# Last expert block of a mixture-of-experts layer written out behind its loop, and two adding gathers moved between two plain ones

## Chip, cores and metric

The kernel runs on one core of a Trainium2 chip. The metric is the device time of one execution in microseconds (us); the median of several executions counts. It was 2407.73 us before (three runs, 2403.47 to 2411.98).

## The reference

One layer of a hybrid encoder over 512 tokens of width 2048 in float32. The first half (norm, projections, a short convolution, a state-space branch, gates, an output projection, norm) isn't touched. The second half is an exact top-2 mixture of 16 experts with a residual and a norm:

```
ids, weights = route(xt, w_router, b_router)        # 2 experts of 16 for each token
xb = xpad[buf_tok].reshape(n_blocks, 128, d)        # token copies sorted by expert, in blocks of 128
def expert_block(xblk, e):
    return (silu(xblk @ w_gate[e]) * (xblk @ w_up[e])) @ w_down[e]
yb = lax.map(expert_block, (xb, block_expert)) * buf_w
out = zeros.at[buf_tok].add(yb)
x = layer_norm(ALPHA * x + out, ln2_g, ln2_b)
```

## The kernel before

Every float32 matrix product is done as three products of rounded parts (lines 124 to 126: high by high, low by high, high by low). An expert's weights come as 24 pieces of 1 MB (16 of the gate and up matrices, 8 of the down matrix). SyncE (SP) issues the loads into a ring of 12 slots; ScalarE (ACT, `hi_expert`, L847) writes each piece's high part `mhi`, VectorE (DVE, `lo_expert`, L1199) its low part `mlo`, both in rings of 4, and TensorE (PE) multiplies. A piece takes PE about 2.7 us, a block about 68.4 us.

Blocks 0 to 15 belong to the 16 experts, one each. An expert with more than 128 rows gets further blocks, up to NBLK = 23 in all; the number used, `blocks`, is only known at run time. PE, ACT and DVE each run a loop over blocks 0 to 14 and then a second loop over the block numbers 15 to 22, whose body is skipped where the number is not under `blocks`. For these inputs `blocks` is 16, so the second loop works once and then passes seven times with nothing in it. SP has such a loop too.

`this_block` does pieces 3 to 23 of a block and, between pieces 17 and 18 and between 20 and 21, prepares the rows of the next block: 16 transposes on PE (`rows_transpose`, L2233), their high parts on ACT (L1107), their low parts on DVE (L1784). Before, this is done in the last block too, on the rows of a block that does not exist. POOL (GpSimd) gathers them for it (`gather`, L706, a list of tokens ahead of it by L714). `next_block` does pieces 0 to 2 (PE) or 0 to 3 (ACT, DVE) of the block that follows, and `block_out` (ACT, L1115) copies the finished block out, after which POOL stores it.

Behind the blocks the four tiles of 128 tokens are summed in `xr`. SP loads each tile's residual rows into `xr` (L594), and POOL adds the rows of the token's first expert by an adding gather (`add_rows(t, 0)`, L777: an indirect DMA that adds to `xr[t]`). For tiles 0 and 1 the second expert's rows are fetched by a plain gather into a buffer of their own (`second_rows`, L783), and DVE adds it (`sum_rows`, L1843). For tiles 2 and 3 a second adding gather does it (`add_rows(t, 1)`), issued once the first has landed. A plain gather has to wait until its buffer, a slot of the weight ring, is free; a small operation on POOL (L796) stands behind that wait. Rows of the last block do not go through memory: PE multiplies them into the sums with a matrix of ones and zeros (L2350, L2351) on top of `xr` itself (L2344). DVE then takes statistics (L1863) and scales (L1857), tile after tile: its order is rows of tile 0, low parts of the last block (L1849), rows of tile 1, statistics of tile 0, of tile 1, of tile 2, of tile 3, last scaling. PE starts tile t from 2 on only when tile t-2 has been centred and both its adding gathers have landed. SP stores the end of the output.

Of the kernel before, what the change touches and what calls it, by code (L numbers as in the profile page):

```python
# [67 lines left out]
PB = 24  # L68
NBLK = E + (2 * T - E) // P
NOVER = NBLK - E  # L70
COUNTS = NBLK + 2
RAW = 4
RD = 2
RM = 4
# [54 lines left out]
def build_trunk(nc, x, in_g, in_b, w_in, conv_w, w_out_a, ssm_a_re, ssm_a_im, ssm_log_dt,  # L129
# [3 lines left out]
    with ctx:  # L133
# [473 lines left out]
        def _(pool):  # L607
# [102 lines left out]
            def gather(b):  # L710

                pool.wait_ge(s_xt, 2 * b)
                pool.wait_ge(s_wk, b)
                pool.dma_start(bidx[:], tok_d[b * P:(b + 1) * P, :]).then_inc(s_bix, 16)  # L714
                pool.wait_ge(s_bix, b * 16 + 16)
                if b < E:

                    count = pool.value_load(tab[0:1, COUNTS + b:COUNTS + b + 1], min_val=0, max_val=T)
                    with pool.If(count <= 64):
                        gather_rows(64, bidx)  # L720
                    with pool.If(count > 64):
                        with pool.If(count <= 96):
                            gather_rows(96, bidx)
                        with pool.If(count > 96):
                            gather_rows(P, bidx)
                else:
                    gather_rows(P, bidx)
# [8 lines left out]
            def store(b):  # L736

                pool.wait_ge(s_yb, b * 2 + 3)
                if b >= E:
                    store_rows(b, P)  # L740
                    stored(b)
                    return
                count = pool.value_load(tab[0:1, COUNTS + b:COUNTS + b + 1], min_val=0, max_val=T)
                with pool.If(count <= 64):
                    store_rows(b, 64)
                with pool.If(count > 64):
                    with pool.If(count <= 96):
                        store_rows(b, 96)
                    with pool.If(count > 96):
                        store_rows(b, P)  # L750
                stored(b)
# [11 lines left out]
            pool.wait_ge(s_sct, 16 * 2 * TT)  # L763
            pool.dma_start(bidx[:], tok_d[0:P, :]).then_inc(s_bix, 16)
            pool.wait_ge(s_tab, 1)
            for b in range(E):
                gather(b + 1)
                if b < E - 1:
                    store(b)
            blocks = pool.value_load(tab[0:1, NBLK + 1:NBLK + 2], min_val=E, max_val=NBLK)  # L770
            for b in range(E, NBLK):
                with pool.If(blocks > b):
                    store(b - 1)
                    gather(b + 1)

            def add_rows(t, k, done):
                pool.indirect_dma_start(  # L777
                    out=xr[:, t, :], out_offset=None, in_=yb_d[:, :],
                    in_offset=bass.IndirectOffsetOnAxis(ap=back[:, t, k:k + 1], axis=0),
                    compute_op=ALU.add).then_inc(done, 16)  # L780
# [13 lines left out]
            for t, slot in enumerate((5, 8)):  # L794
                pool.wait_ge(s_lo, lo_count(blocks, slot - RAWM))
                lk.link(pool.tensor_tensor(zeros[:, 0:2 * TT], zeros[:, 0:2 * TT], zeros[:, 2 * TT:4 * TT], ALU.add))  # L796
                second_rows(t)
            for t in range(2, TT):
                pool.wait_ge(s_xr[t], 16)
                add_rows(t, 0, s_ya[t])  # L800
            for t in range(2, TT):
                pool.wait_ge(s_ya[t], 16)
                add_rows(t, 1, s_yr[t])
# [7 lines left out]
        def _(act):  # L811
# [298 lines left out]
            def block_out(b):  # L1110
                act.wait_ge(s_used, b * PB + (Q_MOE + 24))
                act.wait_ge(s_ybf, b + 1)
                act.wait_ge(s_wk, b + 1)
                for half in range(2):
                    act.activation(ybl[:, halves[half]].rearrange("p (c n) -> p c n", c=2),  # L1115
                                   ex[:, 2 * half:2 * half + 2, :], ACT.Copy, scale=wslot[:, 0:1]).then_inc(s_yb, 1)
# [3 lines left out]
                act.activation(h_hi[:, 4 * c:4 * c + 4, :],  # L1120
                               dn[:, 2 + c, :].rearrange("p (k n) -> p k n", k=4), ACT.Copy).then_inc(s_hh, 1)

            def this_block(b):
                for i in range(RM, PB):
                    hi_expert(b, i)
                    if i == 8:
                        act.wait_ge(s_bix, b * 16 + 16)
                        act.wait_ge(s_yb, b * 2 + 1)
                        act.activation(wslot[:], bidx[:, 1:2].bitcast(F32), ACT.Copy).then_inc(s_wk, 1)
                    if i == 11:  # L1130
                        act.wait_ge(s_used, b * PB + (Q_MOE + 8))
                        for c in range(2):
                            act.activation(hid[:, c * 512:(c + 1) * 512], dn[:, c, :], ACT.Silu)\
                               .then_inc(s_sil, 1)
                    if i == 16:
                        hidden_hi(b, 0)
                    if i == 18:
                        hidden_hi(b, 1)
                    if i == 21:
                        block_rows_hi(b + 1, 0)  # L1140
                    if i == 23:
                        block_rows_hi(b + 1, 1)

            def next_block(b):
                for i in range(PB, PB + RM):
                    hi_expert(b, i)
# [6 lines left out]
                next_block(b)  # L1153
                block_out(b)
            blocks = act.value_load(tab[0:1, NBLK + 1:NBLK + 2], min_val=E, max_val=NBLK)
            with act.Fori(E - 1, NBLK) as b:
                with act.If(b < blocks):
                    this_block(b)
                    with act.If(b < blocks - 1):
                        next_block(b)  # L1160
                        block_out(b)


            act.wait_ge(s_lo, lo_count(blocks, -1))
# [21 lines left out]
        def _(dve):  # L1186
# [586 lines left out]
            lk.go(dve.tensor_copy(tab[:, COUNTS:COUNTS + E], cnt))  # L1773
            lk.go(dve.memset(tab[:, COUNTS + E:COUNTS + NBLK], P))
            lk.go(dve.tensor_copy(tab[:, 0:E], eio[:, 0, :]))
            lk.go(dve.tensor_copy(tab[:, E:NBLK + 1], R[:, 23, 0, 0:NOVER + 1]))
            lk.wait()
            ts(tab[:, NBLK + 1:NBLK + 2], inc[:, E - 1:E], float(E), None, ALU.add).then_inc(s_tab, 1)
# [15 lines left out]
                tt(h_lo[:, 4 * c:4 * c + 4, :], dn[:, 2 + c, :].rearrange("p (k n) -> p k n", k=4),  # L1794
                   h_hi[:, 4 * c:4 * c + 4, :].bitcast(F32), ALU.subtract).then_inc(s_hl, 1)

            def this_block(b):
                for i in range(RM, PB):
                    lo_expert(b, i)
                    if i == 16:  # L1800
                        dve.wait_ge(s_up0, b + 1)
                        hidden(b, 0)
                        hidden_lo(b, 0)
                        dve.wait_ge(s_used, b * PB + (Q_MOE + 16))
                        hidden(b, 1)
                    if i == 18:
                        hidden_lo(b, 1)
                    if i == 21:
                        block_rows_lo(b + 1, 0)
                    if i == 23:  # L1810
                        block_rows_lo(b + 1, 1)

            def next_block(b):
                for i in range(PB, PB + RM):
                    lo_expert(b, i)
# [14 lines left out]
                this_block(b)  # L1830
                next_block(b)
            blocks = dve.value_load(tab[0:1, NBLK + 1:NBLK + 2], min_val=E, max_val=NBLK)
            with dve.Fori(E - 1, NBLK) as b:
                with dve.If(b < blocks):
                    this_block(b)
                    with dve.If(b < blocks - 1):
                        next_block(b)


            def sum_rows(t):  # L1840
# [43 lines left out]
        def _(pe):  # L1884
# [388 lines left out]
                                   mhi[:, i % RM, cs], mlo[:, i % RM, cs], k == 0, k == KF - 1)  # L2273
                mm.then_inc(s_used, 1)

            def this_block(b):
                gate_up_piece(b, 3)
                pe.wait_ge(s_xl, b * 4 + 4)
                for i in range(4, 13):
                    gate_up_piece(b, i)  # L2280
                for i in range(13, 16):
                    piece_ready(b, i)
                    mm = gate_up(i, (0,))
                mm.then_inc(s_up0, 1)
                gate_up(13, (1,)).then_inc(s_used, 1)
                hidden_transpose(b, 0)
                gate_up(14, (1,)).then_inc(s_used, 1)
                gate_up(15, (1,)).then_inc(s_used, 1)
                pe.wait_ge(s_hl, b * 2 + 1)
                pe.wait_ge(s_yb, b * 2 + 1)  # L2290
                down_piece(b, 16)
                hidden_transpose(b, 1)
                down_piece(b, 17)
                pe.wait_ge(s_sil, b * 2 + 2)
                rows_transpose(b + 1, 0)
                down_piece(b, 18)
                down_piece(b, 19)
                pe.wait_ge(s_hl, b * 2 + 2)
                down_piece(b, 20)
                rows_transpose(b + 1, 1)  # L2300
                for i in range(21, PB):
                    down_piece(b, i)

            def next_block(b):
                pe.wait_ge(s_xl, b * 4 + 6)
                for i in range(PB, PB + 3):
                    gate_up_piece(b, i)
# [15 lines left out]
                next_block(b)  # L2323
            pe.wait_ge(s_tab, 1)
            blocks = pe.value_load(tab[0:1, NBLK + 1:NBLK + 2], min_val=E, max_val=NBLK)
            with pe.Fori(E - 1, NBLK) as b:
                with pe.If(b < blocks):
                    this_block(b)
                    with pe.If(b < blocks - 1):
                        next_block(b)  # L2330

            pe.wait_ge(s_xl, blocks * 4 + 4)
            pe.wait_ge(s_exp, 2)
            for t in range(TT):
                banks = (dn, ex)[t % 2]
# [41 lines left out]
```

## Time and profile before

| what | value |
|---|---|
| median of the runs | 2407.73 us |
| the profiled execution's own time | 2407.42 us |
| its span, first to last instruction | 2405.7 us |
| PE busy, share of the span | 2342.0 us, 97% |
| DVE / ACT busy | 68% / 51% |
| mean granted TensorE clock | 0.991 of full |

The profiled execution lies 0.3 us under the median, and 1.7 us of it lie outside the span. The last block ends on PE at about 2364.5 us; the 41 us behind it are the sums and the norm.

### The profile page before, as it was taken

How to read it: one execution, taken by the hardware profiler on the slowest of the kernel's cores; microseconds unless marked ns; L12 is line 12 of the kernel's file. 1: busy time of each engine (PE TensorE's matmuls, PEld its weight loads, DVE VectorE, ACT ScalarE, POOL GpSimd, SP SyncE). 2: the span in 40 equal slices, each digit the busy share in tenths (PEclk: the TensorE clock that was granted, in tenths of full speed). 3: DMA queues.
4: the chain of work that ended last, by engine and by line, in shares of the span. 5: the costliest groups of instructions: out<-in, count | busy, mean ns of one | idle time of the engine just before them, and what ended most of it. 6: DMA issues, size and time to landing. Idle time of an engine off the chain costs nothing.

```text
span 2405.7 us, 29439 instructions
## 1 busy us (share of the span) xinstructions
PE 2342.0 (97%) x11240; PEld 1937.0 (81%) x11240; DVE 1626.6 (68%) x1427; ACT 1238.2 (51%) x965; POOL 139.3 (6%) x204
## 2 busy tenths in 40 slices
PE   6999999999999999999969999999999999999997
PEld 5888888888888888888857888888888888888884
DVE  7766734823333225465667888888888888888887
ACT  4222223122122232333446787777777887777773
POOL 0000110110000010110001000000000000000012
PEclk9999999999999999999989999999999999999998
DMA  8553753758623445576649999999999999999999
GB/s 260 187 140 106 157 125 109 187 155 282 219 89 104 133 155 171 178 258 208 199 177 339 408 407 419 412 383 379 385 389 383 382 395 394 385 384 385 393 397 220
DMA packets 204508, 651.63 MB, mean 271 GB/s; under 512 B 25340, under 2 KB 115668, under 8 KB 145588
## 3 DMA queue, kind: packets, MB, share of 16 engines
q1 hardware_dynamic: 181156, 562.15, 63.9%
q0 software_dynamic: 13568, 63.29, 9.7%
q10 hardware_dynamic: 9712, 25.19, 2.9%
q8 instruction: 50, 0.82, 0.1%
q14 instruction: 22, 0.18, 0.0%
HBM read 593.46 MB, written 60.26 MB: 272 GB/s over the span
## 4 chain that ended last, share of the span: by engine, by line
PE 93%; DVE 3%; DMA 2%; ACT 1%; issue 0%; SPq 0%; POOL 0%; DVEq 0%; ACTq 0%
PE dn L1902 12%; PE dn L1903 12%; PE dn L1904 12%; PE dn L124 11%; PE dn L126 11%; PE dn L125 11%; PE ex L124 5%; PE ex L126 5%; PE ex L125 5%; PE ex L1903 1%; PE ex L1902 1%; PE ex L1904 1%; PE dn L2233 1%; DMA raw<-in_w_up 1%; DMA xr<-yb_d,back 1%; PE ex L2028 1%
## 5 line engine op out<-in xcount | busy, mean ns | idle before, releaser
L1199 DVE TENSOR_TENSOR mlo<-raw,mhi 128x2048 fp32r<-128x2048 f32 x380 | 855.1, 2288 | 106.1 <-ACT mhi L847 105.7
L847 ACT ACTIVATE mhi<-raw 128x2048 fp32r<-128x2048 f32 x384 | 724.1, 1915 | 130.8 <-PE dn L126 88.0
L1194 DVE TENSOR_TENSOR wlo<-raw,whi 128x2048 fp32r<-128x2048 f32 x120 | 275.0, 2292 | 544.0 <-ACT whi L841 543.8
L841 ACT ACTIVATE whi<-raw 128x2048 fp32r<-128x2048 f32 x120 | 229.9, 1916 | 742.0 <-PE dn L1904 606.2
L124 PE MATMUL dn<-mhi,xg_hi 128*128 128x512 f32 x1024 | 401.4, 392 | 7.4 <-DVE xg_lo L1784 4.8
L1902 PE MATMUL dn<-xT_hi,whi 128*128 128x512 f32 x1024 | 401.1, 392 | 0.0
L126 PE MATMUL dn<-mlo,xg_hi 128*128 128x512 f32 x1024 | 399.4, 390 | 0.0
L125 PE MATMUL dn<-mhi,xg_lo 128*128 128x512 f32 x1024 | 399.2, 390 | 0.0
L1904 PE MATMUL dn<-xT_hi,wlo 128*128 128x512 f32 x1024 | 399.0, 390 | 0.0
L1903 PE MATMUL dn<-xT_lo,whi 128*128 128x512 f32 x1024 | 398.9, 390 | 0.0
L124 PEld LDWEIGHTS dn<-mhi,xg_hi 128*128 128x128 f32 x1024 | 192.8, 188 | 48.1 <-DVE xg_lo L1784 5.2
L126 PEld LDWEIGHTS dn<-mlo,xg_hi 128*128 128x128 f32 x1024 | 192.6, 188 | 40.4
L1902 PEld LDWEIGHTS dn<-xT_hi,whi 128*128 128x128 f32 x1024 | 192.6, 188 | 40.2 <-issue 0.4
L1904 PEld LDWEIGHTS dn<-xT_hi,wlo 128*128 128x128 f32 x1024 | 192.5, 188 | 40.1
L125 PEld LDWEIGHTS dn<-mhi,xg_lo 128*128 128x128 f32 x1024 | 192.8, 188 | 39.7
L1903 PEld LDWEIGHTS dn<-xT_lo,whi 128*128 128x128 f32 x1024 | 192.6, 188 | 39.1
L124 PE MATMUL ex<-mhi,h_hi 128*128 128x512 f32 x512 | 204.3, 399 | 0.0
L126 PE MATMUL ex<-mlo,h_hi 128*128 128x512 f32 x512 | 200.3, 391 | 0.0
L125 PE MATMUL ex<-mhi,h_lo 128*128 128x512 f32 x512 | 199.3, 389 | 0.0
L124 PEld LDWEIGHTS ex<-mhi,h_hi 128*128 128x128 f32 x512 | 96.5, 188 | 20.7 <-DVE mlo L1199 0.3
L126 PEld LDWEIGHTS ex<-mlo,h_hi 128*128 128x128 f32 x512 | 96.1, 188 | 20.8
L125 PEld LDWEIGHTS ex<-mhi,h_lo 128*128 128x128 f32 x512 | 96.3, 188 | 18.9
(408 smaller groups left out, 2398.7 us busy)
## 6 DMA issues: line engine op xcount, KB each, us to landing
raw<-in_w_gate SPq DMA_DIRECT2D x128, 1024.0 KB, 9.9
raw<-in_w_up SPq DMA_DIRECT2D x128, 1024.0 KB, 7.7
raw<-in_w_down SPq DMA_DIRECT2D x128, 1024.0 KB, 10.1
raw<-in_w_in SPq DMA_DIRECT2D x64, 1024.0 KB, 5.8
raw<-in_w_o SPq DMA_DIRECT2D x32, 1024.0 KB, 5.4
yb_d<-zrow SPq DMA_DIRECT2D x16, 1024.0 KB, 9.9
raw<-in_w_glu SPq DMA_DIRECT2D x16, 1024.0 KB, 5.4
sg_d<-sgst ACTq DMA_DIRECT2D x32, 256.0 KB, 2.1
```

The lines of the kernel that those rows point to most:

```text
L124: pe.matmul(o, lhsT=x_hi, rhs=w_hi, start=first, stop=False)
L125: pe.matmul(o, lhsT=x_lo, rhs=w_hi, start=False, stop=False)
L126: return pe.matmul(o, lhsT=x_hi, rhs=w_lo, start=False, stop=last)
L841: act.activation(whi[:, s % RD, :], raw[:, s, :], ACT.Copy).then_inc(s_hi, 1)
L847: act.activation(mhi[:, i % RM, :], expert_raw(i % RAWM), ACT.Copy).then_inc(s_hi, 1)
L1194: tt(wlo[:, s % RD, :], raw[:, s, :], whi[:, s % RD, :].bitcast(F32), ALU.subtract).then_inc(s_lo, 1)
L1199: tt(mlo[:, i % RM, :], expert_raw(i % RAWM), mhi[:, i % RM, :].bitcast(F32), ALU.subtract)\
L1902: pe.matmul(o, lhsT=w, rhs=r_, start=first, stop=False)
L1903: pe.matmul(o, lhsT=w, rhs=rl, start=False, stop=False)
L1904: return pe.matmul(o, lhsT=wl, rhs=r_, start=False, stop=last)
L2028: mm = pe.matmul(place(g, r)[:, 1:], lhsT=W[rows, c, g, 1:, :].rearrange("p d h -> p (d h)"), rhs=S[rows, c, g, 0:NCH - 1], start=False, s ...
L2233: mm = pe.transpose(dn[:, 2 * half + k // 4, (k % 4) * P:(k % 4 + 1) * P], by_pair[:, 4 * half + k // 2, k % 2, :], ident[:])
```

## The change

There are two edits. First, PE, ACT and DVE now read `last` = `blocks` - 1 from the table as well, run the second loop over 15 to 21 with the condition `b < last`, and do the last block behind it as code of its own, without the rows of a next block (`follows=False`). POOL gathers rows for a block above 15 only if that block is used. Second, POOL issues the first adding gathers of tiles 2 and 3 right behind the plain gather of tile 0, ahead of the wait for the plain gather of tile 1's buffer. SP's program is unchanged.

```diff
-COUNTS = NBLK + 2
+COUNTS = NBLK + 3
@@ POOL
-            for b in range(E):
+            for b in range(E - 1):
                 gather(b + 1)
-                if b < E - 1:
-                    store(b)
+                store(b)
             for b in range(E, NBLK):
                 with pool.If(blocks > b):
+                    gather(b)
                     store(b - 1)
-                    gather(b + 1)
             for t, slot in enumerate((5, 8)):
                 pool.wait_ge(s_lo, lo_count(blocks, slot - RAWM))
                 lk.link(pool.tensor_tensor(zeros[:, 0:2 * TT], zeros[:, 0:2 * TT], zeros[:, 2 * TT:4 * TT], ALU.add))
                 second_rows(t)
-            for t in range(2, TT):
-                pool.wait_ge(s_xr[t], 16)
-                add_rows(t, 0, s_ya[t])
+                if t == 0:
+                    for t_ in range(2, TT):
+                        pool.wait_ge(s_xr[t_], 16)
+                        add_rows(t_, 0, s_ya[t_])
@@ PE (ACT and DVE alike)
-            def this_block(b):
+            def this_block(b, follows=True):
...
-                rows_transpose(b + 1, 0)
+                if follows:
+                    rows_transpose(b + 1, 0)
...
-            with pe.Fori(E - 1, NBLK) as b:
-                with pe.If(b < blocks):
+            last = pe.value_load(tab[0:1, NBLK + 2:NBLK + 3], min_val=E - 1, max_val=NBLK - 1)
+            with pe.Fori(E - 1, NBLK - 1) as b:
+                with pe.If(b < last):
                     this_block(b)
-                    with pe.If(b < blocks - 1):
-                        next_block(b)
-
-            pe.wait_ge(s_xl, blocks * 4 + 4)
+                    next_block(b)
+            this_block(last, False)
@@ DVE, where the table is built
+            lk.go(ts(tab[:, NBLK + 2:NBLK + 3], inc[:, E - 1:E], float(E - 1), None, ALU.add))
```

How the order moves, first on PE between the loop over blocks 0 to 14 and the second loop. The TENSOR_LOAD rows read `blocks`, and `last`, into a register; the MATMUL rows behind are the start of the second loop's body. Before:

```order
L126 MATMUL dn<-mlo,xg_hi 128x512
L2321 REGISTER_ALU
L2321 COMPARE_AND_BRANCH
L2325 TENSOR_LOAD tab
L2325 ISA x2
L2326 UNCONDITIONAL_BRANCH
L2327 COMPARE_AND_BRANCH
```

Of the change:

```order
L126 MATMUL dn<-mlo,xg_hi 128x512
L2326 REGISTER_ALU
L2326 COMPARE_AND_BRANCH
L2330 TENSOR_LOAD tab
L2330 ISA x2
L2331 TENSOR_LOAD tab
L2331 ISA x2
L2332 UNCONDITIONAL_BRANCH
L2333 COMPARE_AND_BRANCH
```

One more value is read here, and the comparison in the last row now skips the body in all its seven passes.

Next, PE at the end of the second loop: the loop's own counting and branch, and what follows. Before, L2344 (the sums of tile 0) follows, behind one register operation:

```order
L2329 UNCONDITIONAL_BRANCH
L2326 REGISTER_ALU
L2326 COMPARE_AND_BRANCH
L2332 ISA
L2344 MATMUL dn<-xr,ident 128x512 x4
```

Of the change, where L124 is the first product of the last block's piece 3:

```order
L2333 UNCONDITIONAL_BRANCH
L2332 REGISTER_ALU
L2332 COMPARE_AND_BRANCH
L2252 ISA
L124 MATMUL dn<-mhi,xg_hi 128x512
```

So the seven empty passes have moved from behind the last block to the place ahead of its piece 3; behind the last block's final product the sums of tile 0 (now L2349) follow at once. ACT and DVE have the same rows in the same places.

Last, POOL behind the blocks: adding gathers into xr, plain gathers into yg. Before:

```order
L777 DMA xr<-yb_d,back 128x2048 x2
L795 ISA
L796 TENSOR_TENSOR zeros<-zeros 128x8
L783 DMA yg_0_139<-yb_d,back 128x2048
L795 REGISTER_ALU
L796 TENSOR_TENSOR zeros<-zeros 128x8
L783 DMA yg_1_140<-yb_d,back 128x2048
L777 DMA xr<-yb_d,back 128x2048 x4
L788 DMA out<-xr 128x2048 x3
```

Of the change:

```order
L776 DMA xr<-yb_d,back 128x2048 x2
L794 ISA
L795 TENSOR_TENSOR zeros<-zeros 128x8
L782 DMA yg_0_139<-yb_d,back 128x2048
L776 DMA xr<-yb_d,back 128x2048 x2
L794 REGISTER_ALU
L795 TENSOR_TENSOR zeros<-zeros 128x8
L782 DMA yg_1_140<-yb_d,back 128x2048
L776 DMA xr<-yb_d,back 128x2048 x2
L787 DMA out<-xr 128x2048 x3
```

Two adding gathers now stand ahead of the plain gather of tile 1 in POOL's order and in its DMA queue.

## Rows read from the trace of the kernel before

**Rows 1.** The page: engines' busy time, an instruction queue, low parts, the token lists.

```profile
PE 2342.0 (97%) x11240; PEld 1937.0 (81%) x11240; DVE 1626.6 (68%) x1427; ACT 1238.2 (51%) x965; POOL 139.3 (6%) x204
...
q8 instruction: 50, 0.82, 0.1%
...
L1199 DVE TENSOR_TENSOR mlo<-raw,mhi 128x2048 fp32r<-128x2048 f32 x380 | 855.1, 2288 | 106.1 <-ACT mhi L847 105.7
...
bidx<-tok_d POOLq DMA_DIRECT2D x17, 1.0 KB, 5.4
```

**Rows 2.** Chain that ended last, piece by piece: start us, us, what.

```profile
2286.90 0.95 PE dn L2233 x8
...
2354.09 14.94 DMA xr<-yb_d,back
...
2369.29 10.12 DMA xr<-yb_d,back
```

**Rows 3.** Timeline of PE: start, us; in brackets the idle time before and its releaser.

```profile
2304.05 0.39 PE L124 MATMUL dn<-mhi,xg_hi 128*128 128x512 f32 x1
...
2366.27 3.67 PE L2344 MATMUL dn<-xr,ident 128*128 128x512 f32 x8 [1.78 <-issue]
...
2371.64 3.60 PE L2344 MATMUL ex<-xr,ident 128*128 128x512 f32 x8
...
2379.54 5.37 PE L2344 MATMUL dn<-xr,ident 128*128 128x512 f32 x8 [2.46 <-DMA xr<-yb_d,back]
```

**Rows 4.** Timeline of ACT, ahead of the last block and behind it.

```profile
2299.91 3.71 ACT L847 ACTIVATE mhi<-raw 128x2048 fp32r<-128x2048 f32 x2
...
2360.91 0.63 ACT L1166 ACTIVATE ohf<-ohT 128x512 fp32r<-128x512 bf16 x1 [3.51 <-issue]
```

**Rows 5.** Timeline of DVE behind the last block.

```profile
2367.89 2.28 DVE L1843 TENSOR_TENSOR xr<-xr,yg 128x2048 f32<-128x2048 f32 x1
2371.90 2.49 DVE L1863 BATCH_NORM_STATS2 bst<-dn 128x6 f32<-128x512 f32 x4 [1.73 <-PE dn L2351]
...
2378.03 2.48 DVE L1863 BATCH_NORM_STATS2 bst<-ex 128x6 f32<-128x512 f32 x4
...
2386.79 2.49 DVE L1863 BATCH_NORM_STATS2 bst<-dn 128x6 f32<-128x512 f32 x4 [2.58 <-PE dn L2351]
```

**Rows 6.** Timeline of POOL: token lists, gathers of block rows, gathers of the sums.

```profile
2243.82 0.56 POOL L714 DMA_DIRECT2D bidx<-tok_d  x1 [3.19 <-ACT wslot L1129]
2250.62 1.15 POOL L706 DMA_INDIRECT xg<-x_d,bidx  x1 [6.25 <-issue]
...
2312.24 0.55 POOL L714 DMA_DIRECT2D bidx<-tok_d  x1 [1.98 <-ACT wslot L1129]
2317.93 2.32 POOL L706 DMA_INDIRECT xg<-x_d,bidx  x1 [5.14 <-DMA bidx<-tok_d]
...
2345.62 0.99 POOL L783 DMA_INDIRECT yg<-yb_d,back  x1 [0.27 <-POOL zeros L796]
...
2350.37 2.18 POOL L796 TENSOR_TENSOR zeros<-zeros 128x8 int32<-128x8 int32 x1 [3.76 <-DVE mlo L1199]
2352.82 0.96 POOL L783 DMA_INDIRECT yg<-yb_d,back  x1 [0.27 <-POOL zeros L796]
...
2357.63 1.93 POOL L777 DMA_INDIRECT xr<-yb_d,back  x1 [0.30 <-issue]
```

**Rows 7.** Timeline of SP: loads of the residual rows.

```profile
2328.14 5.19 SPq L594 DMA_DIRECT2D xr<-x_d  x4
```

**Rows 8.** DMA issues at 2328.1, 2352.8 and 2357.6 us: KB each, us to landing.

```profile
xr<-x_d SPq DMA_DIRECT2D x1, 1024.0 KB, 8.3
...
yg<-yb_d,back POOLq DMA_INDIRECT x1, 10.4
...
xr<-yb_d,back POOLq DMA_INDIRECT x1, 16.3
```

**Rows 9.** A stretch by windows: length, engines' busy time, clock, DMA share, GB/s.

```profile
2304.34:2328.14 23.80, 23.80 (x107) 19.71 (x106) 20.43 (x10) 18.13 (x12) 2.97 (x3) 1.00 1.01 419
```

More of the change, by code:

```diff
@@ L1138, in this_block @@
                         hidden_hi(b, 1)
-                    if i == 21:
+                    if i == 21 and follows:
                         block_rows_hi(b + 1, 0)
-                    if i == 23:
+                    if i == 23 and follows:
                         block_rows_hi(b + 1, 1)
@@ L1155, in _ @@
             blocks = act.value_load(tab[0:1, NBLK + 1:NBLK + 2], min_val=E, max_val=NBLK)
-            with act.Fori(E - 1, NBLK) as b:
-                with act.If(b < blocks):
+            last = act.value_load(tab[0:1, NBLK + 2:NBLK + 3], min_val=E - 1, max_val=NBLK - 1)
+            with act.Fori(E - 1, NBLK - 1) as b:
+                with act.If(b < last):
                     this_block(b)
-                    with act.If(b < blocks - 1):
-                        next_block(b)
-                        block_out(b)
+                    next_block(b)
+                    block_out(b)
+            this_block(last, False)
             act.wait_ge(s_lo, lo_count(blocks, -1))
@@ L1795, in hidden_lo, with this_block @@
                    h_hi[:, 4 * c:4 * c + 4, :].bitcast(F32), ALU.subtract).then_inc(s_hl, 1)
-            def this_block(b):
+            def this_block(b, follows=True):
                 for i in range(RM, PB):
@@ L1807, in this_block @@
                         hidden_lo(b, 1)
-                    if i == 21:
+                    if i == 21 and follows:
                         block_rows_lo(b + 1, 0)
-                    if i == 23:
+                    if i == 23 and follows:
                         block_rows_lo(b + 1, 1)
@@ L1832, in _ @@
             blocks = dve.value_load(tab[0:1, NBLK + 1:NBLK + 2], min_val=E, max_val=NBLK)
-            with dve.Fori(E - 1, NBLK) as b:
-                with dve.If(b < blocks):
+            last = dve.value_load(tab[0:1, NBLK + 2:NBLK + 3], min_val=E - 1, max_val=NBLK - 1)
+            with dve.Fori(E - 1, NBLK - 1) as b:
+                with dve.If(b < last):
                     this_block(b)
-                    with dve.If(b < blocks - 1):
-                        next_block(b)
+                    next_block(b)
+            this_block(last, False)
             def sum_rows(t):
@@ L2274, in down_piece, with this_block @@
                 mm.then_inc(s_used, 1)
-            def this_block(b):
+            def this_block(b, follows=True):
                 gate_up_piece(b, 3)
@@ L2299, in this_block @@
                 down_piece(b, 20)
-                rows_transpose(b + 1, 1)
+                if follows:
+                    rows_transpose(b + 1, 1)
                 for i in range(21, PB):
@@ L2325, in _ @@
             blocks = pe.value_load(tab[0:1, NBLK + 1:NBLK + 2], min_val=E, max_val=NBLK)
-            with pe.Fori(E - 1, NBLK) as b:
-                with pe.If(b < blocks):
+            last = pe.value_load(tab[0:1, NBLK + 2:NBLK + 3], min_val=E - 1, max_val=NBLK - 1)
+            with pe.Fori(E - 1, NBLK - 1) as b:
+                with pe.If(b < last):
                     this_block(b)
-                    with pe.If(b < blocks - 1):
-                        next_block(b)
-            pe.wait_ge(s_xl, blocks * 4 + 4)
+                    next_block(b)
+            this_block(last, False)
             pe.wait_ge(s_exp, 2)
```

## The prediction

> **What bounds the kernel now.** I read the page first: PE is busy 97% of the span [rows 1], so nearly everywhere a change counts only if it makes PE wait or do less. Then the chain that ended last, piece by piece. Up to the last block it is PE's products, with the transposes of the next rows among them, 0.95 us for eight [rows 2]. Behind the last block it leaves PE: it runs through the first adding gather of tile 2 (issued 2354.09, landed 14.94 us later), the second one (2369.29, 10.12 us), the sums of tile 2 on PE (2379.54), and from 2386.79 DVE's norm to the end [rows 2, 3, 5]. Third, the timelines of the engines there: DVE takes a tile's statistics every 6.13 us (2371.90 to 2378.03) and is idle only 2.58 us, ahead of tile 2 [rows 5]. From tile 2 on it has no pause, so the kernel ends 18.9 us after tile 2's statistics begin (2405.7 - 2386.79), and what delays tile 0 by up to 2.6 us costs nothing.
>
> Last, the DMA. The residual rows of tile 0 land at 2336.4 (2328.14 + 8.3), tile 3's first adding gather at 2373.9 (2357.63 + 16.3) [rows 6 to 8]. Between these, 37.5 us, land seven plain transfers of 1 MB (residual rows of tiles 1 to 3, gain, bias, two plain gathers) and four adding gathers. At 419 GB/s, the rate of full queues [rows 9], a plain one takes 2.5 us, seven take 17.5; that leaves 5.0 us for each adding one, and the two of tiles 2 and 3 do land 4.9 us apart (2369.0, 2373.9) [rows 2, 6, 8]. So there the DMA engines are full, and transfers of POOL's queue land in the order of issue.
>
> **The change, part by part.**
>
> *Ahead of the last block: seven empty passes and a second load of a value.* The price of the passes is read behind the last block, where they stand now: PE idles 1.78 us and ACT 3.51, released by nothing the profile shows [rows 3, 4]. On PE that is what was left after its queue ran dry. One load of a value was hidden ahead of the last block (piece 3 starts at 2304.05 with no idle time in its row) [rows 3], but once the passes use up the queue's cover both loads count. Bound of a load: from token list to gather POOL takes 6.80 us with a load and its branches between (2243.82 to 2250.62) and 5.69 without (2312.24 to 2317.93) [rows 6], so between 0 and 1.1 us. I take half, as part of the 1.1 is branches: two loads 1.1. PE then waits 1.8 + 1.1 = 2.9 us ahead of piece 3, 4.0 at most. Is something else later? ACT starts piece 4's high part at 2299.91 [rows 4]; with 3.5 + 1.1 more it starts at 2304.5, takes 1.86 [rows 4], DVE's low part 2.29 [rows 1]: ready 2308.7. PE wants it at 2304.05 + 2.9 + 2.7 = 2309.7, so 1.0 us is left. If PE's own gap were nothing, this cover is gone and PE would wait 1.9 us for piece 4 instead. So the end is between 1.9 and 4.0; I take 2.9. All later work of the block, and each load and gather that waits for a piece, shifts by it.
>
> The Trainium skill (Runtime: NRT & Kernel Launch, Instruction fetch mechanics) puts a register's load from memory at about 200 ns; by it the two loads would be 0.4 in place of 1.1 and the sum 0.7 us lower. No row here shows a load alone.
>
> *In the last block: 16 transposes less.* Two groups of 0.95 us on PE [rows 2]: -1.9. ACT's and DVE's parts for them lie beside PE's work: nothing. The block ends on PE at 2364.5 (2366.27 - 1.78) [rows 3] + 2.9 - 1.9 = 2365.5.
>
> *Behind the last block: the passes are gone.* Tile 0's sums on PE start at 2365.5 instead of 2366.27. It is not on the chain today.
>
> *POOL's gather for block 16 is gone* (its list at 2312.24, the gather at 2317.93 [rows 6]): 1 MB less in a full queue, 2.5 us.
>
> *SP.* Its program stays, but it waits for the shifted pieces. Tile 0's residual rows are issued at 2331.0 and land at 2336.4 + 2.9 - 2.5 = 2336.8.
>
> *The moved gathers.* The plain gather of tile 0 goes out at 2345.62 + 2.9 = 2348.5, the two adding ones at 2349.8 and, after the 3.5 us that POOL took between them (2354.09 to 2357.63), at 2353.3, free at 2355.5; then the small operation, 2.2 us, and the plain gather of tile 1 at about 2358.0, 5.2 us later than 2352.82 [rows 2, 6]. What is late next is this plain gather. The same eleven transfers take the same 37.5 us, and it is the last of them: it lands at 2336.8 + 37.5 = 2374.3, where it landed at 2363.2 (2352.82 + 10.4) [rows 6, 8]. If nothing were ahead of it, it would land at 2358.0 + 10.4 = 2368.4; that is the other end. I take 2374.3, since transfers land in order in the rows. Queued behind it on DVE is everything: adding tile 1's rows starts at 2374.5 instead of 2367.89, and tile 0's statistics, which stand behind it in DVE's order, at 2376.8 instead of 2371.90 [rows 5]: +4.9. Less the idle 2.6: +2.3. PE, meanwhile, idles some 5 us before tile 1. After 2.5 us of idling its eight L2344 took 5.37 us in place of 3.60 to 3.67, and a tile's sums 7.25 us (2379.54 to 2386.79) [rows 3, 5]. So tile 1's sums end at 2376.8 + 7.25 = 2384.0, where DVE is ready at 2376.8 + 6.13 = 2382.9: +1.1. The second adding gathers land at about 2379 and 2384 and no longer decide.
>
> *Sum.* +2.3 + 1.1 = +3.4 us. The profiled execution was 2407.42, so 2410.8; the median of the runs is 0.3 above it: **2411.1 us**, 0.14% over before.
>
> **The rivals.**
>
> *A, the forecast:* the plain gather of tile 1 becomes the wait.
>
> *B: it isn't held up.* If plain rows pass the adding ones on other DMA engines, it lands near 2368.4. Then DVE adds tile 1's rows when the last block's low parts are done (2367.89 + 1.0 = 2368.9), tile 0's statistics start at 2371.2, those of tile 2 at 2371.2 + 2 x 6.13 = 2383.5, since tile 2's gathers have landed by 2375 (2349.8 + 14.9 + 10.1): -3.3 us, 2404.4. For it: the chain's one pause is removed. Against it: the full 37.5 us. With no cost at the passes (they would have to lie wholly under the queue, against 1.78 us) it would be -6.2, still under 0.3%.
>
> *C, the other side: the jump itself stalls.* Today the passes skip a body that has just run. Of the change they skip one that has not run, to code behind it. If the target has to be fetched first, PE waits one fetch through full DMA queues. A transfer of 1 KB takes 5.4 us from issue to landing, and the instruction queue moves 16 KB at a time (0.82 MB in 50) [rows 1]. So +5.4 at least, 2416.5. It decides from 3.8 us of stall on. Against it: entering the second loop today costs PE nothing [rows 3], so code some way ahead is already there.
>
> The Trainium skill has the rule for this case (Runtime: NRT & Kernel Launch, Instruction fetch mechanics): a taken branch whose target lies outside the window of pages held makes the engine wait for a fetch. By that rule the time would be C's; the trace neither shows such a stall nor excludes it, as no branch in it leads to code not yet run at such a distance.
>
> *D:* ACT's passes are slower than read, and piece 4 is late: within A's range.
>
> **Chances and range.** A 0.62 (own range 2406 to 2416), B 0.22, C 0.12, others 0.04. About 0.3%, 7.2 us, is what a measurement of this kernel can tell from no change (its three runs lie 8.5 us apart). Faster by that needs under 2400.5, beyond B: 0.03. Slower needs over 2415.0: C and the top of A, 0.18. Within: 0.79. The range takes in most of B and the low end of C: 2402.5 to 2418.
>
> **What would show it.** In the changed trace: PE idle ahead of the last block's piece 3 (2.9 us; 1.9 to 4.0); no transposes in the last block; tile 0's sums on PE right behind it; the plain gather of tile 1 issued near 2358 and landing near 2374, with DVE waiting for it; no wait of PE for an adding gather of tile 2. I am wrong if that gather lands before 2370 (B), or if an engine stands more than 4 us ahead of the last block (C).

## The result and the profile after

The median of the changed kernel is 2418.66 us (7 runs, 2417.97 to 2419.92) against 2407.29 us before (7 runs, 2403.47 to 2411.98): ratio 1.0049, interval 1.0039 to 1.0058, or 11.4 us slower. The forecast was 3.4 us slower; 2418.66 lies above the range given. Where the time went is read in the profiled execution, whose span is 2416.3 us.

The page first, the rows that answer to [rows 1]: PE does 16 matrix operations less, and the instruction queue moved two packets of 16 KB more.

```profile
PE 2340.9 (97%) x11224; PEld 1935.2 (80%) x11224; DVE 1624.4 (67%) x1424; ACT 1236.0 (51%) x961; POOL 141.9 (6%) x202
...
q8 instruction: 52, 0.85, 0.1%
```

The timeline of PE (start, us; in brackets the idle time before and its releaser), which answers to [rows 3]: the last product ahead of the boundary, the first one of the last block's piece 3, the sums of tiles 0 to 2.

```profile
2301.62 0.39 PE L126 MATMUL dn<-mlo,xg_hi 128*128 128x512 f32 x1
2311.25 0.79 PE L124 MATMUL dn<-mhi,xg_hi 128*128 128x512 f32 x1 [9.25 <-issue]
...
2372.00 3.59 PE L2349 MATMUL dn<-xr,ident 128*128 128x512 f32 x8
...
2383.77 5.74 PE L2349 MATMUL ex<-xr,ident 128*128 128x512 f32 x8 [6.35 <-DVE xr L1846]
...
2391.20 3.59 PE L2349 MATMUL dn<-xr,ident 128*128 128x512 f32 x8
```

At the boundary PE idles 9.25 us, and nothing that the profile shows releases it. Behind the block the sums of tile 0 follow without idle time, as the change says. The stretch by windows (length, busy time and count of PE, PEld, DVE, ACT, POOL, granted clock, DMA share, GB/s) shows what the gap leaves behind:

```profile
2301.80:2311.20 9.40, 0.20 (x1) 0.00 (x0) 6.70 (x3) 3.58 (x2) 0.10 (x1) 0.72 1.01 390
2311.20:2316.30 5.10, 5.05 (x12) 4.03 (x13) 0.00 (x0) 0.00 (x0) 0.00 (x0) 0.51 0.66 262
2316.30:2320.00 3.70, 3.70 (x18) 3.04 (x17) 1.45 (x1) 2.56 (x2) 0.00 (x0) 1.00 0.00 0
```

After the idle stretch the granted clock is 0.51, the 1.2 GHz level, for 5.1 us and 12 products; at 1.00 a product starts every 0.23 us, so twelve take 2.7: another 2.4 us. In the third row the DMA engines stand still: DVE takes no piece out of the weight ring from 2308.5 to 2318.55, so no slot comes free to load into. The boundary costs 9.25 + 2.4 = 11.7 us.

The instruction queue q8 moved one packet of 16 KB in the half microsecond from 2303.5, which the row below shows (packets, MB, share), a second one from 2309.0 and a third from 2315.0. Before, it moved none between 2296 and 2322. (A queue q14 moves single packets of 8 KB, here at 2299.5, ahead of the gap; the kernel e2 below, whose PE gap is short and has no packet of q8, has one like it, so it is not what makes the gap long. "Instruction packet" means q8 from here on.)

```profile
q8 instruction: 1, 0.02, 11.8%
```

ACT and DVE at the boundary and behind the block, the timelines that answer to [rows 4, 5]:

```profile
2299.87 5.51 ACT L847 ACTIVATE mhi<-raw 128x2048 fp32r<-128x2048 f32 x3 [2.06 <-PE dn L126]
```

```profile
2301.82 6.70 DVE L1200 TENSOR_TENSOR mlo<-raw,mhi 128x2048 fp32r<-128x2048 f32 x3 [3.69 <-ACT mhi L847]
...
2381.33 2.29 DVE L1846 TENSOR_TENSOR xr<-xr,yg 128x2048 f32<-128x2048 f32 x1 [5.68 <-DMA yg<-yb_d,back]
2383.54 2.48 DVE L1866 BATCH_NORM_STATS2 bst<-dn 128x6 f32<-128x512 f32 x4
...
2391.40 2.49 DVE L1866 BATCH_NORM_STATS2 bst<-ex 128x6 f32<-128x512 f32 x4 [1.67 <-PE ex L2356]
...
2397.52 2.48 DVE L1866 BATCH_NORM_STATS2 bst<-dn 128x6 f32<-128x512 f32 x4
```

At its own passes ACT idled 2.06 us and no more, and DVE's three low parts were ready at 2308.5, while PE still stood. Behind the block DVE waits 5.68 us for the plain gather of tile 1, the sums of tile 1 add 1.67, and tile 2 follows without a pause. The chain that ended last has that gather as its one DMA there (start, us), where before it had the adding gathers of tile 2 [rows 2]:

```profile
2362.49 18.75 DMA yg<-yb_d,back
2381.33 2.30 DVE xr L1846
2383.77 5.74 PE ex L2349 x8
```

The bill: 9.25 (gap) + 2.4 (half clock) - 1.9 (16 transposes) + 3.1 (behind the block: 2416.3 - 2372.0 = 44.3 us against 2405.7 - 2364.5 = 41.2) = +12.8 us. The span grew by 10.6, since this execution reached the boundary 2.2 us earlier (last product ahead of it ends 2302.0, before 2304.2), which is program that the change leaves as it was; the medians say 11.4.

### The profile page after: what moved, and what is told of

The parts are those of the page before. It is cut to its first block, busy times and chain, and to the rows that moved or that the text cites. A ratio compares the mean times of both kernels' runs of the same rounds, so it can differ in the third digit from the quotient of the medians.

```text
span 2416.3 us, 29380 instructions
## 1 busy us (share of the span) xinstructions
PE 2340.9 (97%) x11224; PEld 1935.2 (80%) x11224; DVE 1624.4 (67%) x1424; ACT 1236.0 (51%) x961; POOL 141.9 (6%) x202
## 4 chain that ended last, share of the span: by engine, by line
PE 92%; DVE 3%; DMA 2%; ACT 1%; issue 1%; POOL 0%; SPq 0%; ACTq 0%; DVEq 0%
PE dn L1905 12%; PE dn L1907 12%; PE dn L1906 12%; PE dn L124 11%; PE dn L126 11%; PE dn L125 11%; PE ex L124 5%; PE ex L126 5%; PE ex L125 5%; PE ex L1907 1%; PE ex L1906 1%; PE ex L1905 1%; PE dn L2236 1%; DMA raw<-in_w_up 1%; DMA yg<-yb_d,back 1%
## 5 line engine op out<-in xcount | busy, mean ns | idle before, releaser
L124 PE MATMUL dn<-mhi,xg_hi 128*128 128x512 f32 x1024 | 402.2, 393 | 15.4 <-issue 9.2
L124 PEld LDWEIGHTS dn<-mhi,xg_hi 128*128 128x128 f32 x1024 | 193.2, 189 | 56.3 <-issue 9.7
L124 PE MATMUL ex<-mhi,h_hi 128*128 128x512 f32 x512 | 204.2, 399 | 0.0
L124 PEld LDWEIGHTS ex<-mhi,h_hi 128*128 128x128 f32 x512 | 96.5, 188 | 20.8
```

The lines of the kernel that those rows point to most:

```text
L124: pe.matmul(o, lhsT=x_hi, rhs=w_hi, start=first, stop=False)
```

## The experiments

Each ratio is to the kernel before on the same chip, whose median there was 2407.29 us for the change, 2403.05 for e1 to e4, 2406.76 for the four with one loop, 2407.0 for the last two. It is estimated from all the runs of both kernels and can differ from the quotient of the two medians by some parts in ten thousand. Boundary and tail are read in one profiled execution of each kernel. "Boundary" is PE's idle time ahead of piece 3 plus what half-clock products behind it cost over 0.23 us each; "tail" is from the start of tile 0's sums on PE to the end of the span (but from the end of the last block's products, where PE idles between them).

| kernel | median us | ratio (interval) | boundary us | tail us |
|---|---|---|---|---|
| the change | 2418.66 | 1.0049 (1.0039 to 1.0058) | 9.25 + 2.4 | 44.3 |
| e1_one_jump | 2412.22 | 1.0036 (1.0024 to 1.0048) | 3.63 + 1.7 | 44.4 |
| e2_short_body | 2410.59 | 1.0030 (1.0020 to 1.0040) | 2.87 + 3.0 | 44.6 |
| e3_old_gathers | 2416.51 | 1.0058 (1.0045 to 1.0072) | 10.13 + 1.4 | 43.5 |
| e4_gathers_only | 2406.63 | 1.0012 (1.0003 to 1.0021) | as before | 42.4 |
| e5_one_loop | 2409.13 | 1.0008 (0.9999 to 1.0017) | 0 | 44.7 |
| e6_one_loop_old_gathers | 2407.11 | 1.0002 (0.9993 to 1.0011) | 0 | 44.0 |
| e8_one_loop_sp | 2406.66 | 1.0004 (0.9995 to 1.0013) | 0 | 42.2 |
| e9_one_loop_sp_new | 2407.55 | 1.0002 (0.9993 to 1.0011) | 0 | 42.9 |
| e7_two_passes | 2417.15 | 1.0040 (1.0026 to 1.0054) | 5.49 + 1.5 | 43.6 |
| e10_half_body | 2412.35 | 1.0025 (1.0015 to 1.0035) | 3.14 + 2.9 | 44.5 |

**One jump in place of seven passes.** PE goes round the whole second loop at once:

```diff
-            with pe.Fori(E - 1, NBLK - 1) as b:
-                with pe.If(b < last):
+            with pe.If(last > E - 1):
+                with pe.Fori(E - 1, NBLK - 1) as b:
+                    with pe.If(b < last):
```

> The changed kernel with one edit, on TensorE alone: the second loop stands inside one more condition (last > 15), so that TensorE jumps over the whole of it once instead of going through it seven times. The changed kernel takes 2418.7 us, with a gap of 9.25 us ahead of the last block's piece 3 and some 2.4 us of half clock behind it. Theory 1, fetch: the jump lands in code that is not loaded, and TensorE waits for it; a single jump lands there too, so a gap of 6 us or more stays and the time is 2415 to 2419. Theory 2, passes: seven empty passes cost more than was read behind the last block; with one the gap is under 2 us, the half clock goes too, and the time is 2407 to 2409.

```profile
2305.86 0.49 PE L124 MATMUL dn<-mhi,xg_hi 128*128 128x512 f32 x1 [3.63 <-issue]
```

That row is PE's timeline of this kernel. One jump in place of seven passes takes 5.6 us off the gap, and still leaves 3.63: neither theory had that value. Instruction packets show at 2303.0, 2308.5 and 2315.0, as in the change, so seven passes are not needed to bring them.

**Seven passes over a short body.** PE's loop body is cut to one piece, so that the code behind is near. It leaves out the work of further blocks, of which these inputs have none.

```diff
                 with pe.If(b < last):
-                    this_block(b)
-                    next_block(b)
+                    gate_up_piece(b, 3)
```

> The changed kernel with one edit, on TensorE alone: the body of the second loop, which never runs for these inputs, is cut to one piece of 12 products, so the seven empty passes stay but skip 12 products instead of some 300. The kernel no longer computes further blocks, which these inputs don't have. Theory 1, fetch: the target lies near and is loaded; the gap of 9.25 us shrinks to 3 us or less, the half clock goes, 2407 to 2410. Theory 2, passes: seven passes stay, so does the gap, 2417 to 2420.

PE's timeline, then the windows of this kernel:

```profile
2302.18 0.79 PE L124 MATMUL dn<-mhi,xg_hi 128*128 128x512 f32 x1 [2.87 <-DVE mlo L1200]
```

```profile
2299.30:2302.15 2.85, 0.01 (x1) 0.00 (x0) 2.85 (x2) 2.85 (x2) 0.00 (x0) 0.88 1.00 388
2302.15:2308.40 6.25, 6.22 (x15) 4.87 (x16) 3.68 (x2) 1.25 (x2) 0.10 (x1) 0.51 1.03 412
2308.40:2312.00 3.60, 3.60 (x18) 2.96 (x17) 2.29 (x1) 2.42 (x2) 0.00 (x0) 1.00 0.82 312
```

With the same seven passes and two value loads, PE idles 2.87 us, 6.4 less than in the change, and no instruction packet shows before 2319.0. So the distance of the target makes most of the gap, and the packets come with it. (The releaser named is the event that came last by the records; it is a low part that piece 3 does not need.) The windows show what the forecast left out: after only 2.9 us of idling the granted clock is 0.51 for 6.25 us, and 14 products cost 3.0 us extra. The passes alone are worth 5.9 us, not 2.9.

**The two edits apart.** The change without its second edit, and the kernel before with the second edit alone:

```diff
                 second_rows(t)
-                if t == 0:
-                    for t_ in range(2, TT):
-                        pool.wait_ge(s_xr[t_], 16)
-                        add_rows(t_, 0, s_ya[t_])
+            for t in range(2, TT):
+                pool.wait_ge(s_xr[t], 16)
+                add_rows(t, 0, s_ya[t])
```

> The changed kernel with its second edit undone: the first adding gathers of tiles 2 and 3 go out behind the plain gather of tile 1 again. Theory 1 (the plain gather of tile 1 is held up by the adding ones ahead of it): VectorE no longer waits 5.7 us for it, tile 0's statistics come 5 us earlier, tile 2 waits for its second adding gather as before; from the end of the last block on TensorE to the end of the span 41 us instead of 44.1, so 2415 to 2416 us. Theory 2 (the order doesn't matter, the tail is longer for another reason): 2418 to 2419.5.

> The kernel before with the change's second edit alone: the adding gathers moved, everything else as it was. Before is 2407.3 us. Theory 1 (the plain gather is held up): slower by 2 to 4 us, 2409 to 2411. Theory 2 (the moved gathers end the wait of tile 2 and cost nothing): faster by 1 to 3 us, 2404 to 2406.

PE's timeline of the first, DVE's of the second:

```profile
2310.46 0.79 PE L124 MATMUL dn<-mhi,xg_hi 128*128 128x512 f32 x1 [10.13 <-issue]
...
2387.06 1.19 PE L2348 MATMUL dn<-xr,ident 128*128 128x512 f32 x1 [5.39 <-DMA xr<-yb_d,back]
```

```profile
2367.29 2.29 DVE L1844 TENSOR_TENSOR xr<-xr,yg 128x2048 f32<-128x2048 f32 x1 [4.28 <-DMA yg<-yb_d,back]
```

The written-out block alone costs the whole loss (1.0058). The gathers' new order costs 1.2 parts in a thousand by itself and, in the traces, 0.8 us of tail beside the other edit, which the ratios (1.0049 with it, 1.0058 without, intervals overlapping) do not resolve. It trades PE's wait for tile 2's adding gather for DVE's wait for tile 1's plain one. The gather is held up in both kernels of this pair that have the new order: in the change and in e4 it lands 18.7 and 19.4 us after issue, in e3 10.6, against 10.4 in [rows 8]. The kernels with one loop below agree: 19.0 and 16.9 with the new order (e5, e9), 12.2 and 10.0 with the old (e6, e8).

**No second loop at all.** PE, ACT and DVE run one loop with a bound in a register, and the last block stands behind it. The code behind the loop is entered by falling through.

```diff
+            last = pe.value_load(tab[0:1, NBLK + 2:NBLK + 3], min_val=E - 1, max_val=NBLK - 1)
-            with pe.Fori(0, E - 1) as b:
+            with pe.Fori(0, last) as b:
                 this_block(b)
                 next_block(b)
...
-            with pe.Fori(E - 1, NBLK - 1) as b:
-                with pe.If(b < last):
-                    this_block(b)
-                    next_block(b)
             this_block(last, False)
```

> The changed kernel without a second loop on TensorE, ScalarE and VectorE: the first loop runs from 0 to the value of last, read from the table, and the last block stands right behind it, so there are no empty passes and nothing to jump over, for any number of blocks. Theory 1 (fetch and passes make the whole loss ahead of the last block): no gap of more than 0.5 us there, no half clock; what stays of the change is 1.9 us less in the last block and a tail that ends 78.6 us after the first load of residual rows (77.6 before): ratio to before 1.000 to 1.001. Theory 2 (part of the loss is the new code of the last block itself): a gap of 2 us or more stays, ratio over 1.001.

With the gathers in their old order:

> One loop as in the kernel above, and the gathers in their old order. If the tail is set by the DMA chain that begins with SyncE's residual rows, the 1.9 us saved in the last block are given back as a longer wait for tile 2's second adding gather, and the ratio to before is 0.999 to 1.0005, some 1 us under the kernel above. If the tail is set by the end of the last block, it is 0.9985 or less (4 us or more).

DVE's timeline of the first, PE's of the second:

```profile
2372.47 2.29 DVE L1836 TENSOR_TENSOR xr<-xr,yg 128x2048 f32<-128x2048 f32 x1 [5.97 <-DMA yg<-yb_d,back]
```

```profile
2376.46 3.75 PE L2333 MATMUL dn<-xr,ident 128*128 128x512 f32 x4 [6.21 <-DMA xr<-yb_d,back]
```

The gap is gone, and with it 4.1 parts in a thousand against the change (1.0049 to 1.0008), 5.6 with the old order of the gathers (1.0058 to 1.0002). The last block is written out here too and runs once, so that its code is new costs nothing in itself. The first instruction packet comes at 2323.0 and 2319.5, as late as before. The 1.9 us of transposes are saved too, and yet e6 is where the kernel before is: PE reaches the sums earlier and waits 6.21 us for tile 2's adding gather where it waited 2.46 [rows 3]. From SP's issue of the residual rows to the end of the span it is 78.2 us here and 77.6 before (2405.7 - 2328.14). That suggests that the transfers set the end and start no earlier; the next pair tests it.

**SP's loop too.** If those transfers set the end, their start should bring the time. SP has seven passes of its own ahead of the residual rows; here it runs one loop as well, with either order of the gathers.

```diff
+            last = sp.value_load(tab[0:1, NBLK + 2:NBLK + 3], min_val=E - 1, max_val=NBLK - 1)
+            with sp.Fori(0, last) as b:
+                this_block(b, sp.value_load(tab[0:1, bass.ds(b, 1)], min_val=0, max_val=E - 1))
+                next_block(b, sp.value_load(tab[0:1, bass.ds(b + 1, 1)], min_val=0, max_val=E - 1))
+            this_block(last, sp.value_load(tab[0:1, bass.ds(last, 1)], min_val=0, max_val=E - 1))
```

> As the kernel above (one loop, old order of the gathers), and SyncE too has one loop up to last and the last block behind it, so that its empty passes (5.8 us between the last weight load and the first residual rows before) are gone. The residual rows of tile 0 can go out as soon as piece 12 is split, about 3 us earlier. DMA theory: the whole chain of gathers moves up by 2 to 3 us and so does the end: ratio 0.9985 to 0.999. If the end of the last block sets the tail: no gain against the kernel above.

> As the kernel above with the change's order of gathers. The plain gather of tile 1 is again last of six in its queue; the theory that it is held up makes this 0.5 to 2 us slower than the kernel above; the rival, that it only was so because the queue started late, makes it equal or faster.

PE's timeline of e8:

```profile
2377.74 4.60 PE L2330 MATMUL dn<-xr,ident 128*128 128x512 f32 x5 [3.96 <-DMA xr<-yb_d,back]
```

PE's wait shrinks from 6.21 to 3.96 us and the tail by 1.8, but the medians do not move by what can be told, and the 0.9985 to 0.999 of the DMA theory is not met. SP issued the residual rows 3.3 us earlier, yet from that issue to the end of the span it is now 79.7 us (2404.5 - 2324.84), so their start alone does not set the end. In e6 and e8 alike tile 2's first adding gather goes out 6.5 us ahead of the block's end, because in POOL's order it stands behind the plain gathers and their waits for free slots; it only lands sooner (12.1 us after issue against 14.2). Nor can e9 be told from e8, so the 0.5 to 2 us forecast for it stay open. None of the four is faster than the kernel before, and none can be told from it at 95%; e5's interval only just takes in 1.

**Two passes, and half the body.** The first kernel asks whether the jump or each pass costs; it passes twice, which suits up to 17 blocks. The second keeps the seven passes, over a body of ten pieces (some 120 products in place of some 290); like e2 it leaves out the work of further blocks.

```diff
-            with pe.Fori(E - 1, NBLK - 1) as b:
+            with pe.Fori(E - 1, E + 1) as b:
```

```diff
                 with pe.If(b < last):
-                    this_block(b)
-                    next_block(b)
+                    for i in range(3, 13):
+                        gate_up_piece(b, i)
```

> The changed kernel with two empty passes on TensorE in place of seven, the long body as it is. With one jump over the loop TensorE stood 3.6 us, with seven passes over the long body 9.25, with seven over a short body 2.9. If the jump costs one fetch and each pass is paid on top, the gap is 3.6 + 0.9 = 4.5 us (5.65 us for six more passes). If going back and forth between two distant pages makes TensorE wait for a second fetch (they land 5.5 us apart), already two passes cost 7 us or more and the other five are hidden: gap 7 to 9.3 us.

> The changed kernel with seven passes on TensorE over a body of ten pieces, 120 products (with their weight loads about 250 instructions, one 16 KB page or a little more) in place of some 300 products. The body doesn't run for these inputs. If what is loaded reaches a page or more ahead, the target is there: gap 3 us, as with the short body. If every page boundary crossed by a jump costs a fetch: 6 us or more.

PE's timelines:

```profile
2306.84 0.79 PE L124 MATMUL dn<-mhi,xg_hi 128*128 128x512 f32 x1 [5.49 <-issue]
```

```profile
2307.20 0.79 PE L124 MATMUL dn<-mhi,xg_hi 128*128 128x512 f32 x1 [3.14 <-issue]
```

Over the full body one jump, two passes and seven passes leave gaps of 3.63, 5.49 and 9.25 (in e3 10.13) us: 1.9 us from the first to the second, then some 0.75 for each further pass. Over the short body the seven together, loads included, take 2.87, some 0.4 each. But these steps are differences of single executions, and the one profiled of e7 is the fastest of its five: 2411.88 us, where the median is 2417.15, close to the change's 2418.66. Its usual execution may well have had a longer gap, as the theory of a second fetch forecast (7 to 9.3 us); the trace kept, with 5.49, fits neither forecast. Half the body brings one instruction packet (2306.0) and a gap of 3.14, hardly more than the short body's, so a packet by itself need not hold PE up.

## Why the prediction was wrong

- **The gap ahead of piece 3 was sized at 2.9 us, "4.0 at most"; it took 9.25 and 2.4 more at half clock.** This is the step that failed, twice over. The seven passes and two loads as such are 2.9 us indeed, where the code behind is near (2.87 in e2; no run splits that into passes and loads). But (1) over a body that has not run, the passes and the jump took 6.4 us more, and (2) the half clock after a gap was counted for tile 1's sums and not for this gap, where it costs 2.4 us (1.4 to 3.0 in the other kernels). Prices that were read behind the last block, with the body just run and nothing dense behind the gap, did not hold at another place. Had only (2) been counted, the sum would have been +6.4 us, near to what e2 measured, 7.5.
- **Rival C was the right kind, at a chance of 0.12,** and its sign, an engine that stands more than 4 us, came true. It gave at least 5.4 us for one fetch, on top of the 2.9: a gap of 8.3 and 2416.5 us. Over the near body's gap the far one is 6.4 us longer. Yet one jump leaves only 3.63 us in all (e1), so this is not one fetch of 5.4, and C too left out the half clock; that its time lies 2.2 us under the measured one is in part luck. The reason given against C, that entering the second loop costs PE nothing [rows 3], tells of code right ahead and not of code 290 products away; it should have weighed less. The Trainium skill (Runtime: NRT & Kernel Launch, Instruction fetch mechanics) says that a taken branch to a target outside the pages held forces a fetch before execution goes on. By that rule, the trace agrees: packets of 16 KB at 2303.5, 2309.0 and 2315.0 with the full body, one with half of it, none at the boundary with one piece or one loop. That PE stood because of them is argued from this and from the gaps, not seen: no row names a releaser.
- **ACT's cover ahead of piece 4 held.** ACT idled 2.06 us where the prediction had put 4.6.
- **In the last block: -1.9 us, right.** The half clock behind the gap took it back.
- **Behind the block: right.** The gather of tile 1 was to land 8.8 us after the block's end on PE (2374.3 against 2365.5) and landed 9.2 after it (2362.49 + 18.7 = 2381.2 against 2372.0), though it was issued 9.5 us ahead of that end and not 7.5: last in a full queue, it lands when the others are done; tile 0's statistics were to begin 11.3 after it and began 11.5 after it; PE was to lose 1.1 us on tile 1's sums and lost 1.67. The tail was to grow by 2.4 (2409.1 - 2365.5 = 43.6 against 41.2) and grew by 3.1. B, which let the gather pass the adding ones, is excluded here.
- **The forecast of "within 0.3%"** thus rested on the boundary: tail and transposes together are +1.2 us. e5, which has both and no boundary, is at 1.0008 (0.9999 to 1.0017).

What stays open: why seven passes over a far target cost so much more than seven over a near one. The second instruction packet falls into the gap of the change (2309.0) and of e3 (2307.5), but behind the end of e1's and of the one kept of e7, so a second fetch may be part of the 9.25. The runs do not tell a price for each pass from a second fetch. Nor was it tried how long a fetch takes while the DMA engines are idle.

## What to carry to other kernels

Empty passes of a loop are not free, and they are cheapest where the engine has nothing dense behind them; ahead of work that bounds the kernel, run one loop with its bound in a register and let the last round follow by falling through. Price a jump by what lies between it and its target, and any gap of PE by its idle time plus the half clock behind it. Work taken off the engine that bounds a kernel shortens it only until the transfers behind become the end. Find out what releases the last of them: here the first loads went out 3.3 us earlier, the gathers on the chain were issued no earlier, and the medians did not move.

## What the runs showed of the hardware

- A gap of PE of 2.9 us (e2) or 3.1 us (e10) was followed by 14 products at the 1.2 GHz level (granted clock 0.51, 3.0 and 2.9 us lost); one of 3.63 us (e1) was not followed at once: the clock was 1.00 in the gap and for 1.3 us behind it, then 0.53 for 3.6 us (1.7 us lost in all). Gaps of 5.49, 9.25 and 10.13 us lost 1.5, 2.4 and 1.4. So the loss did not grow with the gap.
- A loop whose body is a whole block ran on PE round after round, and then straight into the next code, without an instruction packet (before, none of q8 from 1400 to 2322 us); a jump over such a body brought three, 4.5 to 6.5 us apart while the DMA engines moved about 390 GB/s.
- In the change adding gathers of 1 MB in a full queue landed 4.8 to 6.6 us apart, and the plain gather behind them in the same queue 2.4 us after the last: 18.7 us from issue to landing in place of 10.4.
